# Up projection of a decoder layer: high weights against both halves of the activations in one matmul

**Profiler page.** How to read it: one execution, slowest core, us unless ns; L and a number is a source line. 1 busy time by engine, 2 the same in 40 slices (tenths; PEclk the granted TensorE clock), 3 DMA queues, 4 the chain that set the end, 5 groups by cost and what they waited for, 6 DMA issues and landing times.

```text
span 1765.9 us, 33321 instructions
## 1 busy us (share of the span) xinstructions
PE 1652.6 (94%) x13089; PEld 1617.8 (92%) x13089; DVE 1137.1 (64%) x1192; ACT 775.7 (44%) x906; POOL 78.9 (4%) x52
## 2 busy tenths in 40 slices
PE   3185999999999999999999899999999999999999
PEld 3185999877999999999999899999999999998998
DVE  5797366598787686767687666666666555544443
ACT  3022433576675434333344545444445444433332
POOL 3052000000121000000000000000000000000000
PEclk8596899999999999999999899999999999999999
DMA  8978658576667878878888466666666666656553
GB/s 262 344 255 284 229 191 274 184 245 208 210 216 233 285 277 286 289 274 295 277 303 276 134 186 179 182 185 179 182 186 179 182 186 180 183 170 196 173 165 129
DMA packets 180117, 390.79 MB, mean 221 GB/s; under 512 B 13970, under 2 KB 18622, under 8 KB 179534
## 3 DMA queue, kind: packets, MB, share of 16 engines
q1 hardware_dynamic: 180046, 389.82, 68.7%
HBM read 384.26 MB, written 5.25 MB: 221 GB/s over the span
## 4 chain that ended last, share of the span: by engine, by line
PE 88%; DVE 6%; DMA 4%; ACT 1%; issue 1%; SPq 0%; DVEq 0%; ACTq 0%
PE ps L1144 83%; PE b L1144 5%; DMA ada<-in_w_ada 3%; DVE acc L777 3%; DVE acc_odd L777 1%; DVE h_lo L793 1%; DMA vrows<-in_ffn_conv_w 0%; DVE xn L818 0%; DMA stage<-in_w_in 0%; DVE w_lo L766 0%; PE b L1315 0%; PE ps L1223 0%; ACT w_hi L525 0%; PE b L1460 0%; ACT p L644 0%
## 5 line engine op out<-in xcount | busy, mean ns | idle before, releaser
L766 DVE TENSOR_TENSOR w_lo<-stage,w_hi 128x1024 fp32r<-128x1024 f32 x512 | 628.7, 1231 | 509.3 <-ACT w_hi L525 507.0
L525 ACT ACTIVATE w_hi<-stage 128x1024 fp32r<-128x1024 f32 x528 | 556.4, 1058 | 798.7 <-PE ps L1144 685.8
L1144 PE MATMUL ps<-h_hi,w_hi 128*128 128x256 f32 x2528 | 722.7, 286 | 16.6 <-DVE h_lo L793 16.6
L1144 PE MATMUL ps<-h_lo,w_hi 128*128 128x256 f32 x2528 | 718.9, 284 | 0.0
L1144 PE MATMUL ps<-h_hi,w_lo 128*128 128x256 f32 x2528 | 718.7, 284 | 0.0
L1144 PEld LDWEIGHTS ps<-h_hi,w_hi 128*128 128x128 f32 x2528 | 488.5, 193 | 18.8 <-issue 12.0
L1144 PEld LDWEIGHTS ps<-h_lo,w_hi 128*128 128x128 f32 x2528 | 488.6, 193 | 0.9 <-issue 0.8
L1144 PEld LDWEIGHTS ps<-h_hi,w_lo 128*128 128x128 f32 x2528 | 488.5, 193 | 0.0
L777 DVE SCALAR_TENSOR_TENSOR acc<-ada,cact,acc 128x1024 f32<-128x1024 f32 x156 | 220.8, 1415 | 6.5 <-DMA ada<-in_w_ada 3.8
L1144 PE MATMUL ps<-g_hi,w_hi 128*128 128x256 f32 x704 | 200.6, 285 | 4.1 <-issue 4.1
L1144 PE MATMUL ps<-g_lo,w_hi 128*128 128x256 f32 x704 | 200.2, 284 | 0.0
(11 more groups left out here) (231 smaller groups left out, 1699.6 us busy)
## 6 DMA issues: line engine op xcount, KB each, us to landing
ada<-in_w_ada SPq DMA_DIRECT2D x192, 512.0 KB, 5.1
stage<-in_w_in SPq DMA_DIRECT2D x184, 512.0 KB, 4.1
stage<-in_w_ffn_up SPq DMA_DIRECT2D x176, 512.0 KB, 3.7
stage<-in_w_ffn_down SPq DMA_DIRECT2D x88, 512.0 KB, 4.5
stage<-in_w_branch_gla SPq DMA_DIRECT2D x32, 512.0 KB, 4.7
stage<-in_w_out SPq DMA_DIRECT2D x32, 512.0 KB, 4.9
stage<-in_w_branch_attn SPq DMA_DIRECT2D x16, 512.0 KB, 5.7
x_tok<-in_x SPq DMA_DIRECT2D x1, 2048.0 KB, 7.6
```

The costliest lines, as they stand in the source:

```text
L525: act.activation(w_hi[:, u.slot(k)], stage[:, u.slot(k)], ACT.Copy).then_inc(hi_done, 1)
L766: TT(w_lo[:, u.slot(k)], stage[:, u.slot(k)], w_hi[:, u.slot(k)].bitcast(F32), ALU.subtract).then_inc(lo_done, 1)
L1144: return pe.matmul(out, lhsT, rhs, start=start, stop=stop, skip_group_check=True)
```

**Timings so far.**

| | before |
|---|---|
| time, median of 3 runs | 1770.29 us (1768.89 to 1773.26) |
| span of the profiled execution | 1765.9 us |
| TensorE busy | 1652.6 us, 94% of the span, 13089 matmuls |
| VectorE busy | 1137.1 us, 64% |
| ScalarE busy | 775.7 us, 44% |
| chain that ended last, share of TensorE | 88% |
| HBM traffic | 221 GB/s over the span |

**Reference program.**

```python
def conv_ffn(h, w_up, conv_w, conv_b, w_down):
    S = h.shape[1]
    u = h @ w_up                      # (1, 256, 2048) @ (2048, 11264), float32
    up = jnp.pad(u, ((0, 0), (CONV_WIDTH - 1, 0), (0, 0)))
    y = conv_b
    for tap in range(CONV_WIDTH):
        y = y + conv_w[tap] * up[:, tap:tap + S]
    a, b = jnp.split(y, 2, axis=-1)
    return (jax.nn.silu(a) * b) @ w_down
```

**Patch.** The high and low activations lie side by side in one tile, `h2[P, KT, 2, T]`. A high-weight tile is multiplied with both in one matmul of 512 columns, which fills a whole PSUM bank: columns 0 to 255 get the product with the high half, 256 to 511 that with the low half. The low weights' product of 256 columns is added in the second half. A block so takes four banks, and the up projection's blocks use banks 4 to 7 and 0 to 3 in turn. At a block's end ScalarE copies the four second halves to a new SBUF tile `up`, and VectorE adds the first halves; this add releases the banks. The convolution then reads `up`. The down projection, which is otherwise as before, waits for the release of both halves before its first block. PSUM is allocated as one tensor with the old names as views of it.

```diff
-    h2_hi = sb("h2_hi", 16, [P, KT, T], F32R)
-    h2_lo = sb("h2_lo", 32, [P, KT, T], F32R)
+    h2 = sb("h2", 16, [P, KT, 2, T], F32R)
+    h2_hi, h2_lo = h2[:, :, 0], h2[:, :, 1]
...
+    up = sb("up", 192, [P, NT, T])
...
+    psum = nc.alloc_psum_tensor("ps", [P, 8, NB], F32)
+    ps = psum[:, 0:4].rearrange("p (b c) (j t) -> p b (c j) t", b=2, t=T)
+    b4 = psum[:, 4]
+    b56 = psum[:, 5:7].rearrange("p c (j t) -> p (c j) t", t=T)
+    b7 = psum[:, 7]
...
@@ ScalarE, up projection
                     act.wait_ge(used, u.at(8))
+                    act.activation(up[:], psum[:, 4 * (1 - b):4 * (2 - b), T:2 * T], ACT.Copy).then_inc(lo_half, 1)
                     for k in range(8):
-                        if k < 2:
-                            for j in (2 * k, 2 * k + 1):
+                        hi(u, 8 + AHEAD + k)
+                        if k == 0:
+                            act.wait_ge(ps_free[1 - b], i + (18 + b))
+                            for j in range(NT):
                                 col = i * NT + (b * FT + j)
-                                act.activation(cv[:, j], ps[:, (1 + b) % 2, j], ACT.Identity,
+                                act.activation(cv[:, j], up[:, j], ACT.Identity,
                                                scale=vec[:, 4, ds(col, 1)], bias=vec[:, 1, ds(col, 1)]).then_inc(cv0, 1)
-                        hi(u, 8 + AHEAD + k)
                         if k == 3 and b == 0:
-                            act.wait_ge(ps_free[1], i + 18)
+                            act.wait_ge(cv_done, i * 2 + 1)
@@ VectorE, up projection
+                    dve.wait_ge(lo_half, i * 2 + (b + 1))
+                    TT(up[:], psum[:, 4 * (1 - b):4 * (2 - b), 0:T], up[:], ALU.add).then_inc(ps_free[par], 1)
                     for k in range(8):
                         lo(u, 8 + AHEAD + k)
...
-                                f = STT(out=cv[:, j, 1:T], in0=ps[:, par, j, 0:T - 1], scalar=vec[:, 3, ds(i * NT + (b * FT + j), 1)],
+                                f = STT(out=cv[:, j, 1:T], in0=up[:, j, 0:T - 1], scalar=vec[:, 3, ds(i * NT + (b * FT + j), 1)],
                                         in1=cv[:, j, 1:T], op0=ALU.mult, op1=ALU.add)
...
-                                f = STT(out=cv[:, j, 2:T], in0=ps[:, par, j, 0:T - 2], scalar=vec[:, 2, ds(i * NT + (b * FT + j), 1)],
+                                f = STT(out=cv[:, j, 2:T], in0=up[:, j, 0:T - 2], scalar=vec[:, 2, ds(i * NT + (b * FT + j), 1)],
                                         in1=cv[:, j, 2:T], op0=ALU.mult, op1=ALU.add)
-                                f.then_inc(ps_free[par], 1) if j == NT - 1 else own.note(f)
+                                f.then_inc(cv_done, 1) if j == NT - 1 else own.note(f)
@@ TensorE
+            def up_unit(u, k, b):
+
+                pe.wait_ge(lo_done, u.at(k + 1))
+                s = u.slot(k)
+                for q in range(2):
+                    kt = 2 * k + q
+                    for j in range(NT):
+                        cols = slice(j * P, (j + 1) * P)
+                        bank = psum[:, 4 * (1 - b) + j]
+                        mm(bank, w_hi[:, s, q, cols], h2[:, kt].rearrange("p a t -> p (a t)"), kt == 0)
+                        f = mm(bank[:, T:2 * T], w_lo[:, s, q, cols], h2[:, kt, 0], False, kt == KT - 1)
+                f.then_inc(used, 1)
...
@@ up projection
-                        unit(u, k, par, h2_hi, h2_lo, k == 7)
+                        up_unit(u, k, b)
@@ down projection
-                    pe.wait_ge(ps_free[par], 28 + b)
+                    if b == 0:
+                        pe.wait_ge(ps_free[1], 28)
+                    pe.wait_ge(ps_free[0], 29)
```

More of the change, by code:

```diff
@@ L249, in layer @@
     at = sb("at", 115, [P, 384])
[L251 to L255, removed]
+    psum = nc.alloc_psum_tensor("ps", [P, 8, NB], F32)
[3 more added lines that the diff above has]
+    b7 = psum[:, 7]
+    ps_tok = psum[:, 0:4].rearrange("p (b a) n -> p b a n", b=2)
     modp = b4[:, 0:ADA_COLS]
@@ L314, in layer @@
             sem("n2_sum"), sem("n2_rstd"), sem("h2f"), sem("h2hi_done"), sem("h2_ready"))
-        cv0, sil_done, gf_done, ghi_done, g_ready = (
-            sem("cv0"), sem("sil_done"), sem("gf_done"), sem("ghi_done"), sem("g_ready"))
+        lo_half, cv0, cv_done, sil_done, gf_done, ghi_done, g_ready = (
+            sem("lo_half"), sem("cv0"), sem("cv_done"), sem("sil_done"), sem("gf_done"), sem("ghi_done"), sem("g_ready"))
         out_half, down_half = sem("out_half"), sem("down_half")
@@ L536, in results_out @@
                     act.wait_ge(stored, 16 * (b - 1))
-                act.activation(outs[:, b % 2], b56[:].rearrange("p (a j) t -> p a (j t)", a=2), ACT.Copy).then_inc(outs_ready, 1)
+                act.activation(outs[:, b % 2], b56.rearrange("p (a j) t -> p a (j t)", a=2), ACT.Copy).then_inc(outs_ready, 1)
             act.wait_ge(vec_ready, 1)
@@ L581, in _ @@
                     act.wait_ge(ps_free[(b - 1) % 2], 1)
-                act.activation(sq[:, 0:tiles], (ps[:, 0, 0:2], ps[:, 1], b56[:])[b], ACT.Square).then_inc(qk_sq, 1)
+                act.activation(sq[:, 0:tiles], (ps[:, 0, 0:2], ps[:, 1], b56)[b], ACT.Square).then_inc(qk_sq, 1)
                 act.wait_ge(qk_sum, b + 1)
-                sums = ps[:, 0] if b else b7[:].rearrange("p (j t) -> p j t", j=2)
+                sums = ps[:, 0] if b else b7.rearrange("p (j t) -> p j t", j=2)
                 rstd_of(rstd[:, 0:tiles], sums, DH).then_inc(qk_rstd, 1)
@@ L606, in probs_out @@
                 act.wait_ge(p_tr, g + 1)
-                own(act.activation(pt[:, 0], b7[:], ACT.Copy))
-                act.activation(pt[:, 1:3], b56[:], ACT.Copy).then_inc(pt_ready, 1)
+                own(act.activation(pt[:, 0], b7, ACT.Copy))
+                act.activation(pt[:, 1:3], b56, ACT.Copy).then_inc(pt_ready, 1)
             def attended_hi(g):
@@ L612, in attended_hi @@
                 act.activation(ya_hi[:, 2 * g:2 * g + 2].rearrange("p t (n q) -> p t n q", n=2),
-                               b7[:].rearrange("p (n t q) -> p t n q", n=2, t=2), ACT.Copy).then_inc(yahi_done, 1)
+                               b7.rearrange("p (n t q) -> p t n q", n=2, t=2), ACT.Copy).then_inc(yahi_done, 1)
             for g in range(4):
@@ L673, in _ @@
                 act.wait_ge(o_ps, n + 1)
-                act.activation(osq[:], b56[:], ACT.Square).then_inc(osq_done, 1)
+                act.activation(osq[:], b56, ACT.Square).then_inc(osq_done, 1)
                 hi(u, 9)
@@ L803, in _ @@
             dve.wait_ge(x_tr, 16)
-            dve.tensor_copy(xT[:, 8:10], b4[:].rearrange("p (a t) -> p a t", a=2)).then_inc(xT_dve, 1)
-            dve.tensor_copy(xT[:, 10:14], b56[:]).then_inc(xT_dve, 1)
-            dve.tensor_copy(xT[:, 14:16], b7[:].rearrange("p (a t) -> p a t", a=2)).then_inc(xT_dve, 1)
+            dve.tensor_copy(xT[:, 8:10], b4.rearrange("p (a t) -> p a t", a=2)).then_inc(xT_dve, 1)
+            dve.tensor_copy(xT[:, 10:14], b56).then_inc(xT_dve, 1)
+            dve.tensor_copy(xT[:, 14:16], b7.rearrange("p (a t) -> p a t", a=2)).then_inc(xT_dve, 1)
             dve.wait_ge(cact_ready, 1)
@@ L870, in _ @@
                     dst = qT[:, 4 * (b - 1):4 * b]
-                    STT(out=dst, in0=ps[:, 1] if b == 1 else b56[:], scalar=V_QG, in1=rstd[:], op0=ALU.mult, op1=ALU.mult).then_inc(ps_free[b % 2], 1)
+                    STT(out=dst, in0=ps[:, 1] if b == 1 else b56, scalar=V_QG, in1=rstd[:], op0=ALU.mult, op1=ALU.mult).then_inc(ps_free[b % 2], 1)
             dve.wait_ge(glr_ps, 1)
@@ L914, in attended_lo @@
                 TT(ya_lo[:, 2 * g:2 * g + 2].rearrange("p t (n q) -> p t n q", n=2),
-                   b7[:].rearrange("p (n t q) -> p t n q", n=2, t=2),
+                   b7.rearrange("p (n t q) -> p t n q", n=2, t=2),
                    ya_hi[:, 2 * g:2 * g + 2].rearrange("p t (n q) -> p t n q", n=2).bitcast(F32), ALU.subtract).then_inc(ya_ready, 1)
@@ L1107, in _ @@
                             for j in tiles:
-                                f = STT(out=cv[:, j, 2:T], in0=ps[:, par, j, 0:T - 2], scalar=vec[:, 2, ds(i * NT + (b * FT + j), 1)],
+                                f = STT(out=cv[:, j, 2:T], in0=up[:, j, 0:T - 2], scalar=vec[:, 2, ds(i * NT + (b * FT + j), 1)],
                                         in1=cv[:, j, 2:T], op0=ALU.mult, op1=ALU.add)
-                                f.then_inc(ps_free[par], 1) if j == NT - 1 else own.note(f)
+                                f.then_inc(cv_done, 1) if j == NT - 1 else own.note(f)
                         if k == 3 and b == 1:
-                            dve.wait_ge(ps_free[0], i + 19)
+                            dve.wait_ge(cv_done, i * 2 + 2)
                             dve.wait_ge(sil_done, i + 1)
@@ L1247, in head_sums @@
                 for j in range(0, NT if b else 2, 2):
-                    dst = ps[:, 0, j:j + 2] if b else b7[:].rearrange("p (j t) -> p j t", j=2)
```

(1 more changed line is left out.)

**Outcome.** New time over old: 0.9954, so close to no change.

The changed kernel took 1763.9 us (median of 13 runs, 1756.5 to 1773.3) beside 1773.3 us for the kernel before on the same chip: ratio 0.9954, 95% interval 0.9934 to 0.9975, so 4 to 12 us faster. One of the 13 runs of the kernel before took 3243.5 us; without it its median is 1772.7 us. The profiled execution took 1767.1 us, span 1765.4 us. That is only 0.5 us under the span of the trace before, because the up projection began 3.3 us later in it (991.19 and 987.85 us). The work ahead of it is all but the same in both kernels, and over the eight traces here this start varies from 987.6 to 992.3 us. So the gain is read from the up projection on.

What follows compares the result with a forecast made beforehand. The prediction took TensorE, never idle in the up projection, to bound the kernel where the change acts. A gain of 13.6 us less 4 for the wait at the end gave about 10 us: 1760 us, range 1752 to 1766.

Steps and rivals of the forecast that it cites:

- The gain in the loop: Up projection: merging pairs of 256-column passes into one of 512 cuts a unit from 2.884 to 2.806 us, 13.6 us in all.
- the alternative that the prediction named: Up projection: if a 512-column pass carried only 13 ns over its columns, the gain would be nearer 20 us; no chance given.
- Copy, add and the convolution's first steps: Up projection's blocks: one 1.06 us activation and one 1.2 us VectorE operation per block fit idle time, no wait inside the loop.
- the feared loss at the blocks' edges: Up projection: delayed weight splits lose one microsecond in each of 22 blocks, 22 us, time about 1782 us; chance of slower 0.05.
- The wait at the end: Between up and down projection: the down projection waits for copy and add, about 3 us, perhaps 5 with a clock dip.

**Why the prediction was right, and which of its terms were not.**

The prediction was 1760 us, 10 us under the kernel before, range 1752 to 1766. The changed kernel took 1763.9 us in one set of 13 runs and 1757.7 us in another of 8, ratios 0.9954 and 0.9938 to the kernel before.

**The main cause.** TensorE is busy without a gap through the whole up projection, and each matmul of 256 columns, with its weight load, takes 120.0 ns, about 13 ns more than its columns at 2.4 GHz. Merging the two products over the same high weights removes 1408 of 4224 matmuls and no column. The up projection took 509.4 us before and 500.0, 490.6 and 500.1 us in three traces after. With the wide matmul alone split in two again, all else of the change kept, it took 509.4 us and the kernel 1776.7 us, 0.4% more than before the change. Copy, add, the convolution from SBUF and four banks a block together gave and cost nothing there. Whether the 13 ns belong to the matmul or to its weight load was not separated: the merge removes both.

**The gain in the loop: right in kind, its one number between two that exist.** The prediction priced a 512-column matmul at 230.7 ns, from 60 of them in 13.84 us in an earlier stage of the kernel, and a 256-column one at 120.1 ns, and came to 13.6 us. The up projection gave back 9.4 us in one pace and 18.8 us in the other. The price was mis-sized. In that earlier stage, in the kernel before, the starts lie 226.7 ns apart:

```profile
349.82 0.39 PE L1144 MATMUL ps<-w_lo,h_hi 128*128 128x512 f32 x1
350.05 0.39 PE L1144 MATMUL ps<-w_hi,h_hi 128*128 128x512 f32 x1
350.27 0.39 PE L1144 MATMUL ps<-w_hi,h_lo 128*128 128x512 f32 x1
350.50 0.39 PE L1144 MATMUL ps<-w_lo,h_hi 128*128 128x512 f32 x1
```

A short piece of the chain of waits includes the tail of its last matmul (about 0.17 us here) and some slower steps at its start, together about 0.24 us in 60 steps, or 4 ns each. With 512-column matmuls alone in the up projection, the step was again 226.7 ns. A pair of narrow ones at 240.0 ns less one wide at 226.7 is 13.3 ns, times 1408 is 18.8 us, which is the better pace. That was the alternative that the prediction named, at nearly 20 us. In the other pace the pair of wide and narrow takes 353.3 ns and not 346.7, and 1408 times 6.7 ns, or 9.4 us, is lost. The prediction had no term for this: that alternating widths have two paces stands in none of its rows.

**Copy, add and the convolution's first steps: right.** They were expected to fit in the idle time of ScalarE and VectorE. TensorE had no idle time in the loop (100.00 us busy of 100.00, from 1100 us on), and the feared loss at the blocks' edges, up to 22 us, did not come: with the same 4224 matmuls the up projection took 509.4 us with copy and add and the same without.

**The wait at the end: right in kind, 5 to 6 us where 4 were taken.** TensorE was idle for 3.7 us before the down projection, where the prediction had about 3 us for copy and add. These two took 1.0 and 1.2 us; a weight split of 1.06 us stood ahead of the copy on ScalarE, and one of 1.23 us held the add back a little on VectorE, which the prediction did not count. The first 576 matmuls behind took 70.8 us in two traces and 71.8 in the third, against 576 x 120.0 = 69.1 us. The granted clock in two 6 us stretches around the wait (the number before the last two of each row; 1.00 is 2.4 GHz, 0.50 is 1.2) was:

```profile
1488.00:1494.00 6.00, 3.21 (x19) 2.51 (x17) 2.89 (x3) 3.03 (x3) 0.00 (x0) 1.00 0.58 184
1494.00:1500.00 6.00, 5.11 (x31) 5.12 (x32) 0.70 (x1) 0.56 (x1) 0.00 (x0) 0.72 0.28 88
```

So the wait costs 3.7 us and the lower clock behind it 1.7 to 2.7 us. Exchanging the order of the banks, so that the last up block does not fill those that the down projection begins in, removed both the idle time and the low clock: from the first up matmul to the last activation 755.7 us against 760.3 us at the same pace, 4.6 us less. The Trainium skill, in "TensorE: Matmul & The Clock Gate", part 1, "What's actually happening", describes a gate that halves TensorE's clock after idleness; the trace agrees, with 0.72 mean right behind the wait and 1.00 ahead of it.

**The sum.** In the pace of the first trace 9.4 us of gain less 5.3 us at the end leave about 4 us; from the first up matmul to the last activation that trace has 770.0 us against 773.9 before. In the pace of the second, 18.8 less 6.3 leave about 12.5 us, and that stretch has 760.3 us, 13.5 less. The medians, 9 and 14 us under those of before, probably average over executions of both kinds. The predicted 10 us lay between, so that it was met is in part luck: a wide price too high by 4 ns stood in for a second pace that was not foreseen.

**What stays open.** What decides between 346.7 and 353.3 ns a pair is not known. The pace was the same through the whole loop of a trace, and the kernel and the granted clock of 1.00 were the same in all three. It is not a slower state of the whole execution: the last 480 matmuls of the down projection, all of 256 columns, took 57.6 us in all three. The trace at 346.7 ns and the second of the two at 353.3 ns are from different chips, so the traces do not exclude that the chip decides. Eight runs on one chip (five at 1754 to 1758 us, two at 1768 and 1769) look like both paces on one chip, but that is not shown. Issuing four wide matmuls and then four narrow ones gave 496.6 us in its one trace, 350.8 ns for one of each, so the order seems to matter, but no run here separates the mechanism. Nor do the timed medians settle the size of the wait at the end (1755.9 us without it, 1757.7 us with it, with ratios to the kernel before whose intervals overlap); only the traces do.

**What to carry to other kernels.**

When TensorE is never idle and several matmuls share their stationary tile, putting their moving operands side by side saves a cost per matmul and weight load, not per column: here 13.3 ns, 11% of a 256-column matmul but only some 4% of the three as a whole at best (13.3 of 360.0 ns). Take the price of a matmul from the starts of many single ones, not from the length of a short piece of the chain, whose tail counts too. And when a stage comes to use all banks in turn, end it on those that the next stage does not begin with: a double buffer inside the loop is no buffer at its end.

**What the runs showed that was not expected.**

The same kernel has two paces at the same granted clock of 1.00: 490.6 or 500.1 us for 2816 alternating matmuls of 512 and 256 columns. Uniform streams, at 256 columns (before the change, and with the wide one split) and at 512, showed 120.0 and 226.7 ns a step. The changed kernel's runs spread over 15 to 17 us, those of the kernel with the wide matmul split over 12 us, as those of the kernel before on that chip, and those with the wide ones grouped over 4 us, on another chip.

The cost beside the columns is only there at the higher clock. Right behind the wait at the end of the up projection the clock is at the lower one, 0.50 from 1495 to 1497 us, and the timeline of the changed kernel shows these starts (first the row with the clock, then the timeline):

```profile
1495.00:1497.00 2.00, 2.00 (x10) 2.00 (x11) 0.00 (x0) 0.00 (x0) 0.00 (x0) 0.50 0.72 232
...
1495.48 0.42 PE L1127 MATMUL ps<-g_hi,w_lo 128*128 128x256 f32 x1
1495.69 0.41 PE L1127 MATMUL ps<-g_hi,w_hi 128*128 128x256 f32 x1
1495.91 0.41 PE L1127 MATMUL ps<-g_lo,w_hi 128*128 128x256 f32 x1
1496.12 0.41 PE L1127 MATMUL ps<-g_hi,w_lo 128*128 128x256 f32 x1
```

They are 0.213 us apart, which is 256 columns at 1.2 GHz (213.3 ns) with nothing added. The Trainium skill, in "TensorE: Matmul & The Clock Gate", part 1, "Wait — 56ns, not 53.3ns?", says that back-to-back matmuls step at their columns alone while the clock is low, and at their columns plus about 2.5 ns when it is high. The first half agrees. In size the second does not: this kernel's fp32r matmuls, each with a weight load of its own, show 13.3 ns, and the measurement decides. By the page's 2.5 ns the merge would have been worth an estimated 1408 x 2.5 ns = 3.5 us, less than the 5 to 6 us that the wait at the end took back.
